# A small bias store in DRAM, read in flipped order and turned back by TensorE

## The edit

The bias is stored once (8 x 512) instead of 128 times. The two DMAs of each load read it with a step of one element from partition to partition, which brings the tile with its partitions in reversed order. A new 128 x 128 constant `flip` (the identity with its rows reversed) joins the constant tables. Right ahead of each attention TensorE multiplies the tile by it, in six products of 512 columns, into banks 0 to 5; VectorE then reads the banks and adds the mask into the tile in SBUF, and TensorE starts the attention when that is done. In `c` the compressed bias is also taken from the banks.

```diff
--- before.py
+++ after.py
@@ -111,7 +111,7 @@
         FREED[_name] = _n[by_vector(_name)]
 
 
-CONST_PLAN = [("ident", P), ("ones", P), ("rot", 32), ("causal", ATT), ("dilated", ATT),
+CONST_PLAN = [("ident", P), ("flip", P), ("ones", P), ("rot", 32), ("causal", ATT), ("dilated", ATT),
               ("strict", P), ("incl", P), ("level", 7 * P), ("hsel", KT * 16), ("hselT", KT * P),
               ("dist", 512), ("cmpmask", 2 * NCMP), ("iota", SLOTS), ("eps", 3)]
 VEC_PLAN = [("c", 8), ("ada_b", 144), ("norm_g", 48), ("final_g", 8), ("q_norm", 3), ("kv_norm", 2), ("mu", 48),
@@ -873,6 +873,14 @@
                         last = row_bias(o, bias[0], bias[1], n)
                 return last
 
+            def flip_bias(at, landed):
+
+                pe.wait_ge(S("bias_in"), landed)
+                for b in range(6):
+                    last = mm(bank(b), C("flip"), W(at + b * 512, 512), start=True, stop=True)
+                last.then_inc(S("bias_flipped"), 1)
+                line.next("bias_used")
+
             def ab():
                 pe.wait_ge(S("x_ready"), XR["ab"])
                 mm(bank(7, 512, 0, 0, 8), V("rel_bias", 0, 8, 32), C("dist", 32), start=True,
@@ -892,6 +900,7 @@
                 pe.wait_ge(S("ab_copied"), 4)
                 by_token("ab_gates", 6, 0, 8, 8, 8, ("ab_gate_b", 0)).then_inc(slot_free, 1)
                 pe.wait_ge(S("ab_copied"), 7)
+                flip_bias(A_BM, 32)
                 attention("ab")
 
                 def ls(at, n, hi=P):
@@ -1138,6 +1147,7 @@
                 last.then_inc(slot_free, 1)
                 pe.wait_ge(S("cmp_copied"), 1)
                 pe.wait_ge(S("c_copied"), 6)
+                flip_bias(C_BM, 64)
                 attention("c")
                 pe.wait_ge(S("att_out"), 32)
                 out_proj("c_out", tiles(W(C_O, U)))
@@ -1375,7 +1385,7 @@
 
                 dst = W(at, 8 * ATT).rearrange("p (h c) -> p h c", c=ATT)
                 for lo, hi, tok in ((0, P, 0), (P, ATT, P)):
-                    src = bass.AP(tensor=bias_scratch.tensor, offset=255 - tok, ap=[[4095, P], [512, 8], [1, hi - lo]])
+                    src = bass.AP(tensor=bias_scratch.tensor, offset=P - tok, ap=[[1, P], [512, 8], [1, hi - lo]])
                     act.dma_start(dst[:, :, lo:hi], src).then_inc(S("bias_in"), 16)
 
             def ab():
@@ -1383,8 +1393,7 @@
                 line.next("bias_ready")
                 row = W(A_LS + 512, 512, 0, 8)
                 line.done(fn(row, bank(7, 512, 0, 0, 8), ACT.Copy), "bias_copied")
-                act.dma_start(bias_scratch.rearrange("r (h c) -> h r c", h=8),
-                              row.unsqueeze(1).broadcast_to([8, P, 512])).then_inc(S("bias_stored"), 16)
+                act.dma_start(bias_scratch[:, :], row).then_inc(S("bias_stored"), 16)
                 raw = W(A_RAW, 8 * 259).rearrange("p (i t) -> p i t", t=259)
                 dst = {0: W(A_Q, 1024), 1: W(A_K, 1024), 2: W(A_V, 1024), 5: W(A_BV, 1024), 6: W(A_BO, 1024)}
                 for i in range(7):
@@ -1973,6 +1982,9 @@
 
             BODY["rwkv"] = rwkv
 
+            def bias_banks():
+                return PS[:, 0:6, :].rearrange("p b t -> p (b t)").rearrange("p (h c) -> p h c", c=ATT)
+
             def ab():
                 def ls(at, n, hi=P):
                     return W(A_LS + at, n, 0, hi)
@@ -1980,9 +1992,6 @@
                 raw = W(A_RAW, 8 * 259).rearrange("p (i t) -> p i t", t=259)
                 done(v.memset(raw[:, :, 0:3], 0.0))
 
-                dve.wait_ge(S("bias_in"), 32)
-                bm = W(A_BM, 8 * ATT).rearrange("p (h c) -> p h c", c=ATT)
-                done(tt_(bm, bm, C("dilated").unsqueeze(1).broadcast_to([P, 8, ATT]), ALU.add))
                 dve.wait_ge(S("ab_copied"), 5)
                 qk = tiles(W(A_BQ, 2048))
                 for j in range(4):
@@ -2000,6 +2009,9 @@
                 lf = ls(16, 8).rearrange("p (t h) -> p t h", t=2)
                 done(ts_(lf, g[:, :, 4:8], 0.0, None, ALU.min))
                 done(tt_(lf, lf, sl[:, :, 4:8], ALU.subtract), "lin_fed")
+                line.next("bias_flipped")
+                done(tt_(W(A_BM, 8 * ATT).rearrange("p (h c) -> p h c", c=ATT), bias_banks(),
+                         C("dilated").unsqueeze(1).broadcast_to([P, 8, ATT]), ALU.add), "bias_used")
                 attention("ab")
                 line.next("cumsum_ready")
                 b, bl, gi = ls(24, 8), ls(32, 8), ls(40, 8)
@@ -2248,15 +2260,16 @@
                             pos = V("cmp_pos", 32 * kv + 16 * a, 16).unsqueeze(2).broadcast_to([P, 16, NCMP])
                             last = tt_(dst[:, 16 * a:16 * a + 16, g, :], src[:, :, a:a + NCMP], pos, ALU.add)
                 done(last, "cmpb_ready")
-                dve.wait_ge(S("bias_in"), 64)
+                line.next("bias_flipped")
+                raw = bias_banks()
                 bm = W(C_BM, 8 * ATT).rearrange("p (h c) -> p h c", c=ATT)
                 bc = W(C_BC, 240).rearrange("p (h t n) -> p h t n", h=8, t=2)
                 done(v.memset(W(C_BC, 240), 0.0))
-                v.tensor_copy(bc[:, :, 0, 0:7], bm[:, :, 31:P:16])
-                done(v.tensor_copy(bc[:, :, 1, :], bm[:, :, P + 31:ATT:16]))
+                v.tensor_copy(bc[:, :, 0, 0:7], raw[:, :, 31:P:16])
+                done(v.tensor_copy(bc[:, :, 1, :], raw[:, :, P + 31:ATT:16]))
                 done(tt_(W(C_BC, 240).rearrange("p (h c) -> p h c", h=8), W(C_BC, 240).rearrange("p (h c) -> p h c", h=8),
                          C("cmpmask").unsqueeze(1).broadcast_to([P, 8, 2 * NCMP]), ALU.add))
-                done(tt_(bm, bm, C("causal").unsqueeze(1).broadcast_to([P, 8, ATT]), ALU.add))
+                done(tt_(bm, raw, C("causal").unsqueeze(1).broadcast_to([P, 8, ATT]), ALU.add), "bias_used")
                 dve.wait_ge(S("c_copied"), 6)
                 attention("c")
                 layer_norm("c", 16, by_piece("c_out"))
@@ -2330,6 +2343,7 @@
 
     i = np.arange(P)
     put("ident", np.eye(P))
+    put("flip", np.eye(P)[::-1])
     put("ones", np.ones((P, P)))
     r = np.arange(32)
     put("rot", (r[:, None] == (r[None, :] + 16) % 32), 64)
@@ -2464,7 +2478,7 @@
     nc = bacc.Bacc("TRN2", target_bir_lowering=False, num_devices=1, dynamic_dma_scratch_size=4096)
     args = [nc.dram_tensor(n, v.shape, F32, kind="ExternalInput").ap() for n, v in arrays.items()]
     out = nc.dram_tensor("out", (P, KT * T), F32, kind="ExternalOutput").ap()
-    scratch = nc.dram_tensor("bias_scratch", (P, 8 * 512), F32).ap()
+    scratch = nc.dram_tensor("bias_scratch", (8, 512), F32).ap()
     build(nc, *args, out, scratch)
     r = run_bass_kernel_spmd(nc, [arrays], core_ids=[0])
     got = r.results[0]["out"]
```

## The computation

```python
def _t5_bucket_2(dist):
    n = jnp.maximum(dist, 0)
    exact = REL_BUCKETS // 2
    nf = jnp.maximum(n, 1).astype(jnp.float32)
    large = exact + (jnp.log(nf / exact) / math.log(REL_MAX_DIST_2 / exact)
                     * (REL_BUCKETS - exact)).astype(jnp.int32)
    return jnp.where(n < exact, n, jnp.minimum(large, REL_BUCKETS - 1))

def _t5_bias(table, dist):
    return table.astype(jnp.float32)[_t5_bucket_2(dist)]
...
# mixer ab, in each dilated branch
    bias = _t5_bias(rel_bias, jnp.maximum(j, 0) * dilation).transpose(2, 0, 1)
    logits = jnp.where(valid[None, None, :, None], logits + bias, -jnp.inf)
...
# mixer c, in each block of queries (compressed, selected and window keys)
        return tb[_t5_bucket_2(dist2d)].transpose(2, 3, 0, 1)
    lc = jnp.einsum('bgjqe,bgne->bgjqn', qb, k_cmp) + grouped_bias(dist_c)
    lw = jnp.einsum('bgjqe,bgte->bgjqt', qb, kw) + grouped_bias(dist_w)
```

## The kernel as it stood

| what | value |
| --- | --- |
| median of three runs | 2808.76 us (2808.33 to 2810.25) |
| profiled execution: own time, span | 2808.76 us, 2807.0 us |
| mean granted TensorE clock | 0.937 |
| busy: PE, DVE, ACT | 2534.1 us (90%), 1601.7 us (57%), 997.3 us (36%) |
| chain that ended last: PE, DVE, DMA, ACT | 78%, 13%, 3%, 3% |
| bias store: issued by ACT, ACT goes on | 1554.3 us, 1603.1 us after an idle 32.3 us |
| PE over that time (1553.6 to 1652) | projections, with no gap in the chain |
| attention of `ab`: first score matmul | 1656.50 us |
| attention of `c`: first score matmul, first DVE operation | 2291.70 us, 2292.87 us |
| DVE in `c`: four small operations ahead of the addition | 2229.83 to 2230.98 us |

### Its profile

How to read it: one execution, slowest core, us unless ns; L and a number is a source line. 1 busy time by engine, 2 the same in 40 slices (tenths; PEclk the granted TensorE clock), 3 DMA queues, 4 the chain that set the end, 5 groups by cost and what they waited for, 6 DMA issues and landing times.

```text
span 2807.0 us, 35921 instructions
## 1 busy us (share of the span) xinstructions
PE 2534.1 (90%) x15138; PEld 2195.9 (78%) x15138; DVE 1601.7 (57%) x2209; ACT 997.3 (36%) x1222; POOL 81.6 (3%) x116
## 2 busy tenths in 40 slices
PE   4998878998998968997899996899999998899997
PEld 3998648998997848895899665778887867788886
DVE  6886165776886234542755043555986224546995
ACT  2332143334332112220433031334774023445773
POOL 0000000000000003430000000000000000000000
PEclk9999879999999978997999987899999989899999
DMA  7884304874773310000555510355995330546991
GB/s 299 325 305 175 113 23 150 300 263 166 298 284 145 139 72 1 1 1 30 213 181 207 143 62 0 154 208 220 371 369 237 114 125 1 199 190 263 371 371 59
DMA packets 48263, 501.71 MB, mean 179 GB/s; under 512 B 4968, under 2 KB 9448, under 8 KB 10856
## 3 DMA queue, kind: packets, MB, share of 16 engines
q1 hardware_dynamic: 42480, 490.52, 46.2%
q10 hardware_dynamic: 5624, 8.91, 1.3%
HBM read 496.26 MB, written 3.15 MB: 178 GB/s over the span
## 4 chain that ended last, share of the span: by engine, by line
PE 78%; DVE 13%; DMA 3%; ACT 3%; issue 1%; POOL 1%; ACTq 0%; DVEq 0%; POOLq 0%
PE PS L1020 23%; PE PS L501 20%; PE PS L545 12%; DMA ring<-stream 3%; DVE work L1588 2%; PE PS L466 2%; PE PS L870 2%; PE PS L786 2%; PE PS L799 2%; PE PS L795 1%; DVE w_up_lo L1721 1%; PE PS L1117 1%; PE PS L688 1%; DMA xT<-x_in 1%; PE PS L633 1%
## 5 line engine op out<-in xcount | busy, mean ns | idle before, releaser
L501 PE MATMUL PS<-x_part_hi,w_up_hi 128*128 128x256 f32 x1408 | 407.3, 289 | 32.5 <-DVE x_part_lo L1639 22.6
L501 PE MATMUL PS<-x_part_lo,w_up_hi 128*128 128x256 f32 x1408 | 403.0, 286 | 0.0
L501 PE MATMUL PS<-x_part_hi,w_up_lo 128*128 128x256 f32 x1408 | 402.9, 286 | 0.0
L2108 DVE TENSOR_TENSOR ring_low<-ring,m_w_up 128x2048 fp32r<-128x2048 f32 x128 | 293.1, 2291 | 133.1 <-ACT m_w_up L1446 133.1
L1446 ACT ACTIVATE m_w_up<-ring 128x2048 fp32r<-128x2048 f32 x128 | 245.3, 1917 | 186.3 <-PE PS L1020 186.3
L501 PEld LDWEIGHTS PS<-x_part_hi,w_up_hi 128*128 128x128 f32 x1408 | 275.2, 195 | 35.7 <-issue 24.1
L501 PEld LDWEIGHTS PS<-x_part_lo,w_up_hi 128*128 128x128 f32 x1408 | 275.4, 196 | 0.0
L501 PEld LDWEIGHTS PS<-x_part_hi,w_up_lo 128*128 128x128 f32 x1408 | 275.1, 195 | 0.0
L1020 PE MATMUL PS<-m_w_up,xg_hi 128*128 128x512 f32 x640 | 254.1, 397 | 3.9 <-DVE work L2122 3.9
L1020 PE MATMUL PS<-ring_low,xg_hi 128*128 128x512 f32 x640 | 253.2, 396 | 0.0
L1020 PE MATMUL PS<-m_w_up,xg_lo 128*128 128x512 f32 x640 | 252.8, 395 | 0.0
(11 more groups left out here) (440 smaller groups left out, 4466.7 us busy)
## 6 DMA issues: line engine op xcount, KB each, us to landing
ring<-stream SPq DMA_DIRECT2D x133, 2048.0 KB, 7.8
ring<-stream SPq DMA_DIRECT2D x88, 1536.0 KB, 6.7
work<-stream SPq DMA_DIRECT2D x48, 1024.0 KB, 7.9
hT<-stream SPq DMA_DIRECT2D x16, 1024.0 KB, 7.3
ring<-stream SPq DMA_DIRECT2D x3, 1152.0 KB, 5.6
const<-const_tables ACTq DMA_DIRECT2D x1, 2272.5 KB, 18.4
bias_scratch<-work ACTq DMA_DIRECT2D x1, 2048.0 KB
work<-bias_scratch ACTq DMA_DIRECT2D x2, 1024.0 KB, 9.4
```

The lines of the kernel that those rows point to most:

```text
L501: last = mm(out, w[a][:, lo:lo + P], x[b][:, at:at + T], start=start and i == 0, stop=stop and i == 2, skip_group_check=skip)
L2108: tt_(ring_low[n][:, part], ring[n][:, part], m_w_up[g % 3][:, :].bitcast(F32), ALU.subtract).then_inc(S("up_split"), 1)
```

## On the chip

New time over old: 1.006, so slower.

The kernel after takes 2825.46 us (median of five runs, 2820.23 to 2827.19), beside 2808.33 us before in the same comparison: a ratio of 1.006, with a 95% interval of 1.0045 to 1.0075. The change costs 17.1 us, between 12.6 and 21.1 us by the interval. The profiled execution has a span of 2825.1 us beside 2807.0 us.

What follows compares the result with a forecast made beforehand. TensorE's projections, then a chain of ScalarE, VectorE and TensorE from the first attention scores, bound the kernel in turn. Plus 6.5 us in ab and plus 12 us in c sum to plus 18.5 us, 2827 us, between 2820 and 2834.

Steps and rivals of the forecast that it cites:

- The DMA side: Smaller store of the bias and ScalarE's shorter wait: they buy nothing, as TensorE runs through that wait.
- The price of the products: Six fp32 products of 512 columns at the start of each attention: some 7.5 us.
- The split: Of the six products ahead of each attention, three at half clock and three at full, some 7.5 us.
- `c`, 12 us: Before c's scores nothing hides 7.5 us of flip, 1.15 of small operations and 3.36 of addition: plus 12 us.
- `ab`, 6.5 us: In ab the first reciprocal comes at 1672.3 instead of 1665.81, ScalarE's table loads hiding the rest: plus 6.5 us.
- The step that failed: ab after the addition: first scores 1.3 us, three rounds of maxima 3.6, so first reciprocal at 1672.3 instead of 1665.81.
- The strongest way to the other side: Flips lift the clock over the attentions, TensorE saves some 15 us, kernel near 2812 us; any faster outcome got 0.02.

## Looking back

### Why the prediction was right, and where its terms missed

The prediction said that the additions of the bias were off the path before, so that the smaller store and the shorter wait of ScalarE bring nothing; that six products and then the addition now stand in front of both attentions; and that this costs 6.5 us in `ab` and 12 us in `c`, 18.5 us in all, 2827 us. Measured were 2825.46 us, 17.1 us more than before.

**The main cause** is the work put between the last projection and the first scores, twice: the attention can't begin before it is done. In `ab` six products of 7.1 us and an addition of 3.4 us; in `c` the same and 1.2 us of small operations, 11.8 us from the flip's start to the first scores. With the flip in `ab` alone the kernel took 2814.99 us, a ratio of 1.0036 to the kernel before (2805.21 us on that chip), with the flip in `c` alone 2812.98 us, 1.0032. Together that makes 1.0068, beside 1.006 for the whole change.

**The DMA side is worth nothing: right.** With the small store and the new reads alone, without the flips, the kernel took 2807.29 us beside 2805.21 us, a ratio of 1.0005 (0.9995 to 1.0015). ScalarE's idle stretch shrank from 32.3 us to 13.9 us, but TensorE was busy with projections the whole time and did not need it.

**The price of the products: near, by a sum that does not come out.** The prediction took three products at half clock and three at full, 7.5 us. By its own prices, 1.87 us for a product at half clock and 0.86 at full, that split makes 8.2 us. The flips took 7.06 and 7.04 us on the chain, with a granted clock of 0.76 and 0.77. At 0.43 us for a record at full clock and 0.86 at half, some four and a half of the twelve records ran at half clock, an estimate from these numbers. The split assumed six, and 1.87 us for two of them is more than the 1.72 us that the flip shows; the slip in the sum hid both misses. Nor was the clock back at 1557 us behind the bias product, as the prediction read: 0.58 from 1556 to 1558 means half clock for most of that window. The Trainium skill, in "TensorE: Matmul & The Clock Gate", section "Wait — 56ns, not 53.3ns?", gives 426.7 ns from one matmul of 512 columns to the next at the lower clock and 215.7 ns at the higher. The trace shows 0.86 and 0.43 us for one record of an fp32 product, two of which make a product: about twice the page's figure at either clock.

**`c`, 12 us: right at the place, less at the end.** The scores came 11.8 us after the flip's start. Of this, some 2 us came back later: from the first scores to the output projection 58.3 us instead of 59.0, and from there to the last products of the router 47.5 us instead of 48.7. The windows of these two stretches (stretch, us, PE busy and records, granted clock, DMA share, GB/s), before:

```profile
2291.70:2350.74 59.04, 51.15 (x241) 0.86 0.00 1
2350.74:2399.40 48.66, 42.76 (x198) 0.91 0.00 1
```

After:

```profile
2311.81:2370.14 58.33, 49.97 (x240) 0.87 0.00 1
2370.14:2417.60 47.46, 41.55 (x198) 0.95 0.00 0
```

The prediction had no such term. The same 2 us come back in both runs that flip in `c` alone, and in none without a flip there.

**`ab`, 6.5 us: the term that was too small; it measured 9.3 us.** Even that is less than the work put in, because before the change this place waited for ScalarE's table loads and activations, and they now run during the flip. The chain of the kernel before, from the end of the gates to the first exponentials:

```profile
1657.06 1.28 ACT L1409
...
1658.59 1.28 ACT L1410
...
1660.20 1.28 ACT L1412
...
1661.50 1.91 ACT work L1412
...
1663.43 1.28 ACT L1250
```

So far the prediction had it. The step that failed ended at the first reciprocal, which belongs to the softmax of the first item of the attention, and took the rest of the phase as merely shifted. Up to the first reciprocal the delay is 7.3 us: the first scores took 1.8 us until VectorE could read them, not 1.3, and three rounds of maxima 4.3 us, not 3.6, because the third round waited 0.57 us for TensorE's scores. The other 2 us arise behind it, in windows that hold the same work before and after (stretch, us, PE busy and records, granted clock, DMA share, GB/s). Before, from the first reciprocal to the last value product, and from there to the output projection:

```profile
1665.81:1687.90 22.09, 21.29 (x72) 0.59 0.00 1
1687.90:1730.93 43.03, 17.91 (x93) 0.69 0.00 0
```

After:

```profile
1671.27:1694.60 23.33, 22.53 (x72) 0.55 0.00 1
1694.60:1738.33 43.73, 18.60 (x95) 0.67 0.00 0
```

The same attention takes 1.2 us more at a clock of 0.55 instead of 0.59, and the linear part of `ab` behind it 0.7 us more at 0.67 instead of 0.69; in both, TensorE's busy time grows by the same amount. With the flip in `ab` alone the stretch from the first reciprocal to the output projection took 66.9 us, after the whole change 67.1, and 65.0 to 65.1 in every run without a flip in `ab`. A further 0.9 us arises between `ab`'s output projection and `c`'s attention, 0.5 of it in that projection (30.4 us instead of 30.0). That the clock is the reason, here and behind `c`, is read from these windows; no run changed the clock alone.

**That the total came out so close is in part luck.** `ab` and what follows it cost 10.2 us instead of 6.5. Against that stand 0.2 us less at `c`'s scores, 2.0 us that came back behind them, and 1.9 us ahead of the bias product, where nothing of the flip has run yet: 18.1 us between the two spans, beside the 18.5 of the prediction.

**The strongest way to the other side** was that the flips lift the clock and it stays up over the attentions. It did not happen: the clock was back at 0.50 from `ab`'s first scores to the first reciprocal, 0.55 over the rest of that attention, and 0.87 over `c`'s attention beside 0.86 before. The prediction took the products of both attentions at 0.50; for `c` that holds only for the first stretch, so there was less to gain there than it assumed.

**Where the end of new work is waited for** decides a good part of its price. With `c`'s flip alone, moved ahead of the long run of compression products, `c`'s scores came 4.8 us later than before instead of 11.7. The addition and the small operations, 4.8 us from the flip's end to the scores where it had stood, hid behind those products, and the products themselves took 27.8 us instead of 29.4 at a higher clock. Even so the kernel took 2810.29 us, more than the 2805.21 us before.

What stays open: the kernel after reached `ab`'s bias product 1.9 us earlier than the profile before, and so did the four other profiles with the enlarged constants, by 1.0 to 3.3 us. With one profile of the kernel before, chance and the moved addresses can't be told apart: its 23 runs on one chip spread from 2801.04 to 2811.95 us. The kernel with the small store, the new reads and the enlarged constants, but without flips, shows no gain from it over the whole time.

### What to carry to other kernels

Before paying for a cheaper transfer, see whether anything waits for it: a wait of 32 us on an engine that nobody waits for is worth nothing, and a tile that was ready 40 us early can be late after the change. Where the order of work allows it, put work that replaces a transfer ahead of a long run of products, with the wait for its result behind that run: here that took the delay of `c`'s scores from 11.7 to 4.8 us. At the seam between projections and attention every microsecond of it counts. Price products at such a seam by the clock that the rows show right there, and look at the clock of the stretch behind as well.

### What the runs showed of the hardware that was not expected

The 128x3072 fp32 addition took 3357 ns with its source in the banks and 3357 to 3359 ns with its source in SBUF, so reading the six banks in place cost nothing in this operation itself.

The clock fell to its lower level (1.2 GHz) at a place where TensorE shows no idle time: ahead of `ab`'s flip stood the 32 records of the gates, of 8 columns each, without a gap and at a granted clock of 1.00, and the flip began with one record of 512 columns every 0.86 us. In the kernel before, the clock was 0.55 at the same place, so it is not the flip that brings the fall. The flip that was moved behind the gates of `c`, records of 24 columns, ran its first record at full clock and the next four at half.
